# State-space groups of a hybrid decoder step: outputs stored from the token-major buffer, convolution taps moved between the decay products, one low weight part made ahead of the state product

## The chip, the cores and the metric

The kernel runs on one core of one Trainium2 chip. The metric is device time in microseconds (us), the median of several runs. TensorE (PE) multiplies matrices, VectorE (DVE) and ScalarE (ACT) work elementwise and can read PSUM, GpSimd (POOL) works elementwise on SBUF, and SyncE (SP) and ACT issue DMAs on queues of their own. The engines run side by side, each its own instructions in order, and meet only in semaphores.

## What is computed

One layer of a decoder for a prompt of 1024 tokens and 8 sample tokens (1032 columns, `NT`; `T` is 1024, `NB` is 8). Every product with a weight matrix is wanted in full fp32 precision. The part that matters here is the state-space mixer, cut from the reference:

```python
xbc, ssm_buf_new = causal_dwconv(xbc, ssm_buf, ssm_conv_w)        # 4 taps
xbc = jax.nn.silu(xbc + ssm_conv_b).astype(f32)
xs_, Bm, Cm = split_cols(xbc, (SSM_DINNER, SSM_BC, SSM_BC))
...
y_b, ssm_S_new = ssd_chunked(xs_, dt, A, Bm, Cm, ssm_S)           # decay products, states of 8 groups
y_b = y_b + ssm_D[:, None] * xs_                                  # the skip product
y_b = y_b.reshape(Bsz, L, SSM_DINNER) * jax.nn.silu(z)
y_b = rmsnorm(y_b.reshape(Bsz, L, SSM_GROUPS, SSM_DINNER // SSM_GROUPS), ...)
merged = sigmoid(gate_a) * (o_a @ w_gdn_up) + sigmoid(gate_b) * (y_b @ w_ssm_up)
```

## The kernel before

The program is written out by hand for each engine; the order of the instructions and every semaphore wait stand in the source. It runs in stages: setup, eight heads of the delta-rule mixer, their gates, eight groups of the state-space mixer (from 1410 us to 2281 us of the profiled span), the projections that merge both, cross-attention and the MLP.

**Weights.** A projection is split in parts that PE takes at its fast rate. A slab is 1024 x 128 of a weight matrix. SP loads it, ACT makes its rounded high part (`high_weights`, L1468, tile `whe`), POOL the low rest (`low_weights`, L2785, tile `wle`, in place of the slab), and PE does three matmuls for each block, L941 to L943 (high by high, high by low, low by high). There are two slots; a slab is loaded once PE is through with the one before the last.

**The state-space groups.** A group has 256 channels of x, in two tiles of 128, its own B and C, and a gate z. While group g is scanned, the six slabs of group g+1 (B, x0, x1, C, z0, z1) are projected in pieces, called fills. PE's order within a group is: transposes of the tail rows (`rw`, L1176), a fill of 24 matmuls, transposes of B (L1181), 24, transposes of x into four PSUM banks (`tx0` to `tx3`, L1186), 48, the tail's transposes (`t8`, L1191), the products of B and C (`cb0`, `cb1`, L1194), 72, then eight chunks c=0..7 of 128 tokens, each with a state update (`su`, L1204), an output (`y`, L1212, and L1216, which needs the state that DVE updated in the chunk before) and a fill of 24. Then come the final state (L1227), 24, the sample tokens' products (L1233), 48, a norm sum (`n8`, L1239), and the transposes of the finished output (`to0` to `to3`, L1244). The second half of the 48 behind `tx` is the first that needs the low part of the second slab (index 7 in `low_weights`).

PSUM banks 3 to 7 go round: a product may start once the bank's last user has read it. `t8` takes the bank after `tb1`, and `cb0` and `cb1` take the banks of `tx0` and `tx1`.

**DVE** in a group: small copies; per bank `tx` three products (L2375): x by dt into `xdt`, x by decayed dt into `xdd`, x by D, the skip product, into `yt`; small products; the two gates of z (`mix` 4 and 5, L2333); the copy of `t8` (L2394); the masks of `cb` (L2399); three decay products `weights(0..2)` (L2407); the chunks, the fourth product `weights(3)` in chunk 3; the sample tokens' states (from L2464); the norm; and at the end the finished output out of PSUM (L2490). Between these lie the convolutions for group g+1, four channel tiles (units) of four taps: the table `BESIDE_S` says after which chunk which (unit, tap) is done. Tap 0 is one instruction (L1992), each other tap two (L1996 for the prompt, L1998 for the samples). "mix0" to "mix3" (L2327) end a unit.

**POOL** makes the low parts of index 7 to 12 and between them multiplies the sample states by their decay (`ssd`, L2856, two instructions), which DVE needs at L2464. Index 7 is made for the slab behind `tx`, index 10 for the one from chunk 5 on, 12 for group g+2's first.

**ACT** in a group: rows and their six small stores (L1790, L1791), evacuations of projected pieces (L1717, L1720), B's copy, the stores of group g-1 (`stores`: two of sample states, L1751, and two of the output, L1756), the decay exponentials (`decays`, L1765 and L1769), the high parts, tanh, squares, norm scales (L1838).

**The output buffer.** `yo` holds the finished output of a group, two tiles of 128 x 1032, and lies over `xdt` and the head of `xdd`. So the next group's products L2375 wait until both stores have landed (`yb_stored`):

## Time and profile before

| | |
|---|---|
| runs | 3840.22 us median of 3 (3839.23 to 3844.23) |
| the profiled execution | 3847.61 us, its span 3845.8 us |
| granted TensorE clock, mean over the span | 0.939 of full speed |
| PE busy | 3496.4 us (91%) |
| DVE busy | 1728.4 us (45%) |
| ACT busy | 977.9 us (25%) |
| POOL busy | 977.0 us (25%) |
| chain that ended last, by engine | PE 67%, issue 15%, DVE 9%, POOL 3%, ACT 3%, DMA 3% |

The shares are means over stages with different limits. In the state-space groups DVE is nearly as full as PE. A group takes about 112 us, and groups 1 to 5 run alike to a tenth of a us, so one group (from 1652.57 us, where PE begins `cb0` of group 2, to the same place of group 3 at 1764.95 us) is read below for all. Times that are written "T+x" count from that place.

### The profile page before, as it was taken

How to read it: one execution, taken by the hardware profiler on the slowest of the kernel's cores; microseconds unless marked ns; L12 is line 12 of the kernel's file. 1: busy time of each engine (PE TensorE's matmuls, PEld its weight loads, DVE VectorE, ACT ScalarE, POOL GpSimd, SP SyncE). 2: the span in 40 equal slices, each digit the busy share in tenths (PEclk: the TensorE clock that was granted, in tenths of full speed). 3: DMA queues.
4: the chain of work that ended last, by engine and by line, in shares of the span. 5: the costliest groups of instructions: out<-in, count | busy, mean ns of one | idle time of the engine just before them, and what ended most of it. 6: DMA issues, size and time to landing. Idle time of an engine off the chain costs nothing.

```text
span 3845.8 us, 55485 instructions
## 1 busy us (share of the span) xinstructions
PE 3496.4 (91%) x21535; PEld 3256.2 (85%) x21535; DVE 1728.4 (45%) x2696; ACT 977.9 (25%) x2173; POOL 977.0 (25%) x437
## 2 busy tenths in 40 slices
PE   6899999899799999999998759999978999999998
PEld 5889988888799898888888746667955999999998
DVE  4665665555410057877777741121044232314143
ACT  4332333332221134334434410011132110101010
POOL 3222232213212121111111100000422444444442
PEclk8999999999899999999999879999977999999999
DMA  3111011111032323222222343113311111111111
GB/s 116 46 46 29 27 39 45 39 39 29 11 122 77 91 57 82 55 83 77 80 81 78 95 159 106 44 49 90 124 62 69 44 50 44 48 46 48 45 49 62
DMA packets 330329, 248.37 MB, mean 65 GB/s; under 512 B 11172, under 2 KB 309741, under 8 KB 330149
## 3 DMA queue, kind: packets, MB, share of 16 engines
q1 hardware_dynamic: 295230, 211.29, 18.8%
q10 hardware_dynamic: 34992, 35.58, 2.7%
q8 instruction: 76, 1.25, 0.1%
q14 instruction: 31, 0.25, 0.0%
HBM read 200.52 MB, written 46.78 MB: 64 GB/s over the span
## 4 chain that ended last, share of the span: by engine, by line
PE 67%; issue 15%; DVE 9%; POOL 3%; ACT 3%; DMA 3%; ACTq 0%; SPq 0%; DVEq 0%; POOLq 0%
PE psum L923 9%; PE psum L1327 8%; PE psum L1329 8%; PE psum L1328 8%; PE psum L941 6%; PE psum L942 6%; PE psum L943 6%; PE psum L1057 3%; PE psum L1065 2%; PE psum L1069 2%; POOL wle L2785 1%; PE psum L1358 1%; DVE arena L1996 1%; PE psum L1377 1%; PE psum L1295 1%
## 5 line engine op out<-in xcount | busy, mean ns | idle before, releaser
L941 PE MATMUL psum<-xh,whe 128*128 128x344 f32 x2304 | 788.8, 342 | 43.5 <-POOL wle L2785 40.0
L942 PE MATMUL psum<-xl,whe 128*128 128x344 f32 x2304 | 755.7, 328 | 0.0
L943 PE MATMUL psum<-xh,wle 128*128 128x344 f32 x2304 | 753.0, 327 | 0.0
L2785 POOL TENSOR_TENSOR wle<-slab,whe 128x1024 fp32r<-128x1024 f32 x104 | 255.9, 2461 | 1406.8 <-ACT whe L1468 1386.5
L941 PEld LDWEIGHTS psum<-xh,whe 128*128 128x128 f32 x2304 | 453.0, 197 | 49.5 <-issue 34.5
L2876 POOL TENSOR_SCALAR wparts<-slab 128x1024 fp32r<-128x1024 f32 x80 | 221.8, 2773 | 969.0 <-POOLq L68 969.0
L942 PEld LDWEIGHTS psum<-xl,whe 128*128 128x128 f32 x2304 | 452.0, 196 | 0.5
L943 PEld LDWEIGHTS psum<-xh,wle 128*128 128x128 f32 x2304 | 450.1, 195 | 0.0
L1327 PE MATMUL psum<-at,wparts 128*128 128x344 f32 x960 | 308.9, 322 | 9.7 <-DVE r L2696 5.2
L1329 PE MATMUL psum<-at,wparts 128*128 128x344 f32 x960 | 307.5, 320 | 0.0
L1328 PE MATMUL psum<-xlow,wparts 128*128 128x344 f32 x960 | 307.0, 320 | 0.0
L923 PE MATMUL psum<-arena,slab 128*128 128x344 f32 x768 | 228.9, 460 | 26.3 <-DMA arena<-d_yb 18.2
L1327 PE MATMUL psum<-hB,wparts 128*128 128x344 f32 x768 | 245.6, 320 | 0.0
L1328 PE MATMUL psum<-r,wparts 128*128 128x344 f32 x768 | 245.4, 320 | 0.0
L1329 PE MATMUL psum<-hB,wparts 128*128 128x344 f32 x768 | 244.9, 319 | 0.0
L923 PEld LDWEIGHTS psum<-arena,slab 128*128 128x128 f32 x768 | 148.4, 194 | 105.0 <-issue 31.1
L2877 POOL TENSOR_TENSOR wparts<-slab,wparts 128x1024 fp32r<-128x1024 f32 x80 | 207.6, 2595 | 6.7
L1434 ACT ACTIVATE arena<-psum 128x512 f32<-128x512 f32 (+5 forms) x226 | 104.9, 478 | 376.6 <-PE psum L1057 250.9
L1327 PEld LDWEIGHTS psum<-at,wparts 128*128 128x128 f32 x960 | 181.6, 189 | 11.4 <-DVE r L2696 6.2
L1329 PEld LDWEIGHTS psum<-at,wparts 128*128 128x128 f32 x960 | 181.6, 189 | 0.0
L1328 PEld LDWEIGHTS psum<-xlow,wparts 128*128 128x128 f32 x960 | 180.8, 188 | 0.0
L2814 POOL TENSOR_TENSOR arena<-arena,tables 128x1024 f32<-128x1024 f32 x56 | 140.5, 2516 | 154.4 <-POOLq L68 154.4
(402 smaller groups left out, 6241.4 us busy)
## 6 DMA issues: line engine op xcount, KB each, us to landing
slab<-in_w_in_dram SPq DMA_DIRECT2D x96, 512.0 KB, 4.0
arena<-d_rows SPq DMA_DIRECT2D x40, 512.0 KB, 5.2
slab<-in_w_ff_up_dram SPq DMA_DIRECT2D x32, 512.0 KB, 4.1
slab<-in_w_ff_down_dram SPq DMA_DIRECT2D x32, 512.0 KB, 4.2
out_dram<-arena ACTq DMA_DIRECT2D x24, 512.0 KB, 3.3
d_yb<-arena ACTq DMA_DIRECT2D x16, 516.0 KB, 5.3
arena<-in_state_ssm_dram SPq DMA_DIRECT2D x16, 512.0 KB, 6.4
slab<-in_w_ssm_up_dram SPq DMA_DIRECT2D x16, 512.0 KB, 4.1
```

The source lines that it names most:

```text
L923: mm = pe.matmul(psum[:, n, 0:GW], slabv[(base + u) % 2][:, k, :], src[:, k, n * GW:(n + 1) * GW], start=(k == 0 and u not in join), stop= ...
L941: pe.matmul(out, w_hi, a_hi, start=(k == 0), stop=False)
L942: pe.matmul(out, w_hi, a_lo, start=False, stop=False)
L943: mm = pe.matmul(out, w_lo, a_hi, start=False, stop=(k == KT - 1))
L1057: pe.matmul(cols(bk, i), cols(aml[L % 2], 4 * j + i), cols(Y, 4 * j + i), start=True, stop=True) for i in range(4)))
L1327: pe.matmul(out, w_hi, x_hi, start=(k == 0), stop=False)
L1328: pe.matmul(out, w_hi, x_lo, start=False, stop=False)
L1329: mm = pe.matmul(out, w_lo, x_hi, start=False, stop=(k == KT - 1))
L2785: pool.tensor_tensor(rounded(wle[slot]), slab[slot][:, :], whe[slot], ALU.subtract).then_inc(wlo_ready, 1)
L2814: pool.tensor_tensor(aml[L % 2].rearrange("p (c i) -> p c i", c=NC), amat.rearrange("p (c i) -> p c i", c=NC), per_chunk(cols(lvl, L), NC) ...
L2876: do(pool.tensor_scalar(rounded(wh[slot]), slab[slot][:, :], 1.0, None, ALU.mult))
L2877: pool.tensor_tensor(rounded(wl[slot]), slab[slot][:, :], wh[slot], ALU.subtract).then_inc(w_split, 1)
```

## The change

Four edits in the state-space groups.

1. The finished output is no longer written to `yo` but back into `yt`, out of whose transposes it comes; in `yt` a tile's tokens lie in four pieces of 256. The eight sample columns get two small buffers, `yo8`. Each tile is stored by two DMAs instead of one: 128 x 4 pieces of 1 KB, and 128 rows of 32 bytes. `yb_stored` counts 64 a group instead of 32.
2. Nothing overlaps `xdt` any more, so the products into `xdt` and `xdd` do not wait for `yb_stored`. The skip products into `yt` do; they are moved behind the copy of `t8`, and with them the release of the four `tx` banks.
3. `BESIDE_S`: unit 0's taps move from chunks 0 and 1 to the decay products, and units 1 and 2 are spread anew.
4. POOL makes the low part of index 10 before the state product, not after it.

```diff
-        yo = [arena[:, cut[0] - 4 * T + q * NT:cut[0] - 4 * T + (q + 1) * NT] for q in range(2)]
...
-        yt = carve(2 * T)
+        yt = carve(2 * T + 2 * NB)
+        yo8 = [yt[:, 2 * T + q * NB:2 * T + (q + 1) * NB] for q in range(2)]
...
                 act.wait_ge(yb_ready, g + 1)
                 for q in range(2):
-                    act.dma_start(d_yb[bass.ds(2 * g + q, 1)].rearrange("o p t -> p (o t)"), yo[q]
+                    tile = d_yb[bass.ds(2 * g + q, 1)].rearrange("o p t -> p (o t)")
+                    act.dma_start(tile[:, 0:T].rearrange("p (c t) -> p c t", c=4),
+                                  yt[:, 0:2 * T].rearrange("p (c s t) -> p c s t", c=4, s=2)[:, :, q, :]
                                   ).then_inc(yb_stored, 16)
+                    act.dma_start(tile[:, T:NT], yo8[q]).then_inc(yb_stored, 16)
...
-            BESIDE_S = {"scan0": [(0, 0), (0, 1)], "scan1": [(0, 2), (0, 3)], "scan2": [(1, 0), (1, 1)],
-                        "scan3": [(1, 2), (1, 3), "mix0"], "scan4": [(2, 0), (2, 1)], "scan5": [(2, 2), (2, 3), "mix1"],
-                        "scan7": [(3, 0), (3, 1), (3, 2), (3, 3), "mix2"], "end": ["mix3"]}
+            BESIDE_S = {"weights0": [(0, 0)], "weights1": [(0, 1)], "weights2": [(0, 2), (0, 3)],
+                        "scan0": [(1, 0)], "scan1": [(1, 1)], "scan2": [(1, 2)],
+                        "scan3": [(1, 3), "mix0"], "scan4": [(2, 0)], "scan5": [(2, 1), (2, 2), "mix1"],
+                        "scan6": [(2, 3)], "scan7": [(3, 0), (3, 1), (3, 2), (3, 3), "mix2"], "end": ["mix3"]}
...
-                wait(dve, yb_stored, 32 * g)
                 for j in range(4):
                     bk = got(G, f"tx{j}", g).rearrange("p (c r e) -> p c r e", c=2, r=HPG)
-                    for t, dst in ((dt, xdt), (dtd, xdd), (None, yt)):
...
-                    give(G, f"tx{j}", ins)
+                    for t, dst in ((dt, xdt), (dtd, xdd)):
...
                 dve.sem_inc(bc8_ready, 1)
+                wait(dve, yb_stored, 64 * g)
+                for j in range(4):
+                    bk = got(G, f"tx{j}", g).rearrange("p (c r e) -> p c r e", c=2, r=HPG)
+                    give(G, f"tx{j}", dve.tensor_tensor(by_pair(yt, j), bk, skip, ALU.mult))
...
                     dve.tensor_tensor(m, m, per_chunk(cbm[:, q * 2 * P:(q + 1) * 2 * P], HPG), ALU.mult
                                       ).then_inc(ml_ready, 1)
+                    beside(f"weights{q}")
...
-                        ins = dve.tensor_scalar(yo[q][:, 2 * P * p:2 * P * (p + 1)], bk[:, 2 * P * q:2 * P * (q + 1)],
+                        ins = dve.tensor_scalar(yt[:, 512 * p + 2 * P * q:512 * p + 2 * P * (q + 1)], bk[:, 2 * P * q:2 * P * (q + 1)],
                                                 snw[:, q:q + 1], None, ALU.mult)
...
-                if more:
-                    low_weights((6 * g, W_SSM + 7))
-                for index in range(8, 10):
+                for index in range(7, 11):
                     if more:
                         low_weights((6 * g, W_SSM + index))
                 pool.wait_ge(shx_ready, g + 1)
...
-                for index in range(10, 12 + then):
+                for index in range(11, 12 + then):
```

What moves is shown at three places, within the loop over groups 1 to 5. First DVE, from the copy of `t8` to the first state update of the scan, before (L2399 masks `cb`, L2407 is a decay product, L2420 the first state):

```order
L2394 COPY tables<-psum 8x256 [waits bank_full5]
L2399 TENSOR_TENSOR arena<-psum,triu 128x512 [waits bank_taken5,bank_full6]
...
L2399 TENSOR_TENSOR arena<-psum,triu 128x512 [waits bank_full7]
...
L2407 TENSOR_TENSOR arena<-arena 128x1024 [waits sdec_exp]
...
L2420 COPY tables<-psum 128x256 [waits bank_taken3,bank_taken4,bank_taken7,bank_full5,bank_taken6,ecs_ready]
```

and with the change (L2398 is the copy, L2404 the skip products, L2407 masks `cb`, L2415 a decay product, L1996, L2000 and L2002 taps, L2429 the first state):

```order
L2398 COPY tables<-psum 8x256 [waits bank_full5]
...
L2404 ISA [waits bank_full6,yb_stored]
L2404 TENSOR_TENSOR arena<-psum,dcol 128x512
L2404 TENSOR_TENSOR arena<-psum,dcol 128x512 [waits bank_full7]
...
L2407 TENSOR_TENSOR arena<-psum,triu 128x512 [waits bank_full6]
...
L2415 TENSOR_TENSOR arena<-arena 128x1024 [waits sdec_exp]
...
L1996 TENSOR_SCALAR arena<-arena,tables 128x1032 [waits proj_taken]
...
L2000 SCALAR_TENSOR_TENSOR arena<-arena,tables 128x1024
L2002 SCALAR_TENSOR_TENSOR arena<-tables,arena 128x8
...
L2429 COPY tables<-psum 128x256 [waits bank_taken3,bank_taken4,bank_taken7,bank_full5,bank_taken6,ecs_ready]
```

The four skip products stand between the copy and the masks, and behind each decay product stand taps of unit 0. Second ACT, at the stores of the group before, before and with the change (L1765 and L1768 begin the decay exponentials, which stand ahead of the high part of index 7):

```order
L1751 DMA out_dram<-arena 128x8x128 [waits y8sq_ready]
L1751 DMA out_dram<-arena 128x8x128
L1756 DMA d_yb<-arena 128x1032 [waits yb_ready]
L1756 DMA d_yb<-arena 128x1032
L1765 ACTIVATE arena<-arena,shs 128x128 [waits csb_loaded0,shs_ready]
```

```order
L1751 DMA out_dram<-arena 128x8x128 [waits y8sq_ready]
L1751 DMA out_dram<-arena 128x8x128
L1757 DMA d_yb<-arena 128x4x256 [waits yb_ready]
L1760 DMA d_yb<-arena 128x8
L1757 DMA d_yb<-arena 128x4x256
L1760 DMA d_yb<-arena 128x8
L1768 ACTIVATE arena<-arena,shs 128x128 [waits csb_loaded0,shs_ready]
```

Four issues stand where two did. Third POOL, from the low part of index 9 to that of index 11, before and with the change (L2785 and L2794 are low parts, L2856 and L2863 the state products):

```order
L2785 TENSOR_TENSOR wle_54<-slab,whe_52 128x1024 [waits whi_ready]
...
L2856 TENSOR_TENSOR arena<-arena,tables 128x1024 [waits ssd_loaded]
L2856 TENSOR_TENSOR arena<-arena,tables 128x1024
...
L2785 TENSOR_TENSOR wle_53<-slab,whe_51 128x1024 [waits whi_ready]
...
L2785 TENSOR_TENSOR wle_54<-slab,whe_52 128x1024 [waits whi_ready]
```

```order
L2794 TENSOR_TENSOR wle_54<-slab,whe_52 128x1024 [waits whi_ready]
...
L2794 TENSOR_TENSOR wle_53<-slab,whe_51 128x1024 [waits whi_ready]
...
L2863 TENSOR_TENSOR arena<-arena,tables 128x1024 [waits ssd_loaded]
L2863 TENSOR_TENSOR arena<-arena,tables 128x1024
...
L2794 TENSOR_TENSOR wle_54<-slab,whe_52 128x1024 [waits whi_ready]
```

The two state products now stand behind the low part of index 10. PE's order is the same in both.

## Rows read from the trace of the kernel before

**Rows 1.** Busy time by stretch: T to `n8`, `n8` to the next T.

```profile
core 0: us, PE busy (x) PEld busy (x) DVE busy (x) ACT busy (x) POOL busy (x), PEclk, DMA share, GB/s
1652.57:1735.31 82.74, 77.88 (x498) 75.89 (x497) 69.27 (x103) 26.54 (x59) 16.83 (x7) 0.96 0.19 52
1735.31:1764.95 29.64, 25.08 (x147) 24.51 (x147) 16.06 (x36) 18.02 (x41) 2.35 (x1) 0.83 0.49 143
```

**Rows 2.** PE in order of time: start, us, line, out<-in, [idle before <-releaser].

```profile
1646.08 0.65 PE L941 MATMUL psum<-xh,whe 128*128 128x344 f32 x1 [3.48 <-POOL wle L2785]
...
1652.57 1.95 PE L1194 MATMUL psum<-arena 128*128 128x128 f32 x16
...
1682.28 0.59 PE L1204 MATMUL psum<-arena 128*128 128x256 f32 x2
...
1735.31 0.61 PE L1239 MATMUL psum<-tables,ones 128*128 128x8 f32 x4 [0.80 <-DVE tables L2477]
...
1764.95 1.95 PE L1194 MATMUL psum<-arena 128*128 128x128 f32 x16
```

**Rows 3.** Waits from 1400 to 2300 us: total us, times, longest.

```profile
DVE arena L2375 <- DMA d_yb<-arena: 76.9, 7, 11.7
...
PE psum L1216 <- DVE tables L2426: 28.6, 15, 3.8
```

**Rows 4.** ACT in order of time, the output's stores and the decay exponentials.

```profile
1636.03 2.53 ACTq L1756 DMA_DIRECT2D d_yb<-arena  x2
1638.68 2.45 ACT L1765 ACTIVATE arena<-arena,shs 128x128 f32<-128x128 f32 x8 [2.74 <-issue]
```

**Rows 5.** The output's stores, L1756: issue time min/median/max in ns, and landing.

```profile
L1756 ACTq DMA_DIRECT2D d_yb<-arena x16: 352/1236/1382, 1524.4 to 2277.8; - x16
...
DMA to landing us min/median/max: 2.7/5.3/5.9
```

**Rows 6.** POOL in order of time: index 7, index 9, state products, index 10.

```profile
1643.59 2.36 POOL L2785 TENSOR_TENSOR wle<-slab,whe 128x1024 fp32r<-128x1024 f32 x1 [31.89 <-ACT whe L1468]
...
1672.46 2.40 POOL L2785 TENSOR_TENSOR wle<-slab,whe 128x1024 fp32r<-128x1024 f32 x1 [16.02 <-ACT whe L1468]
1674.82 4.92 POOL L2856 TENSOR_TENSOR arena<-arena,tables 128x1024 f32<-128x1024 f32 x2
...
1684.04 2.40 POOL L2785 TENSOR_TENSOR wle<-slab,whe 128x1024 fp32r<-128x1024 f32 x1 [4.30 <-ACT whe L1468]
```

**Rows 7.** The state products, L2856: ns min/median/max, first and last start.

```profile
L2856 POOL TENSOR_TENSOR arena<-arena,tables x16: 1897/2088/2880, 1451.6 to 2207.1; 128x1024 f32<-128x1024 f32 x16
```

**Rows 8.** The taps in the state-space groups: ns min/median/max, first and last start.

```profile
L1992 DVE TENSOR_SCALAR arena<-arena,tables x32: 816/818/820, 1354.3 to 2163.4; 128x1032 f32<-128x1032 f32 x32
...
L1996 DVE SCALAR_TENSOR_TENSOR arena<-arena,tables x96: 1279/1285/3452, 1355.2 to 2167.1; 128x1024 f32<-128x1024 f32 x96
...
L1998 DVE SCALAR_TENSOR_TENSOR arena<-tables,arena x96: 211/222/2379, 1356.4 to 2168.3; 128x8 f32<-128x8 f32 x96
```

**Rows 9.** DVE in order of time: skip product, mixes, copy, states, sample states.

```profile
1649.30 0.68 DVE L2375 TENSOR_TENSOR arena<-psum,dcol 128x512 f32<-128x512 f32 x1
...
1650.53 2.38 DVE L2333 SCALAR_TENSOR_TENSOR arena<-arena 128x1032 f32<-128x1032 f32 x2
...
1653.30 0.41 DVE L2394 COPY tables<-psum 8x256 f32<-8x256 f32 x1
...
1666.41 0.42 DVE L2420 COPY tables<-psum 128x256 f32<-128x256 f32 x1 [6.62 <-PE psum L1204]
...
1687.69 0.42 DVE L2423 TENSOR_TENSOR tables<-tables,shs 128x256 f32<-128x256 f32 x1
...
1696.19 0.43 DVE L2423 TENSOR_TENSOR tables<-tables,shs 128x256 f32<-128x256 f32 x1 [0.23 <-DVE arena L2327]
...
1722.55 1.89 DVE L2467 TENSOR_TENSOR arena<-arena 128x512 f32<-128x512 f32 x1
```

**Rows 10.** PE's wait in group 0, chunk 5; the stretch behind it, columns as in Rows 1.

```profile
1473.54 0.91 PE L1216 MATMUL psum<-tables,arena 128*128 128x256 f32 x2 [1.56 <-DVE tables L2426]
...
1473.90:1477.30 3.40, 3.40 (x14) 3.20 (x13) 3.26 (x6) 0.10 (x2) 0.00 (x0) 0.50 1.10 235
```

More of the change, by code:

```diff
@@ L754, in body @@
                     upb_slab(0, 0, 0)
-                    sp.wait_ge(yb_stored, 32 * SG_N // 2)
+                    sp.wait_ge(yb_stored, 64 * SG_N // 2)
                     sp.wait_ge(proj_full, 3 * W_UPB)
@@ L787, in _ @@
             sp.wait_ge(phase_done, 20)
-            sp.wait_ge(yb_stored, 32 * SG_N)
+            sp.wait_ge(yb_stored, 64 * SG_N)
             sp.dma_start(ybv[1], d_yb[KT:2 * KT].rearrange("k p t -> p k t")).then_inc(yb_loaded[1], 16)
@@ L1850, in _ @@
             stores(SG_N - 1)
-            for s_ in (ssd_stored, stf_stored, yb_stored):
+            for s_ in (ssd_stored, stf_stored):
                 act.wait_ge(s_, 32 * SG_N)
+            act.wait_ge(yb_stored, 64 * SG_N)
             act.wait_ge(srw_stored, 96 * SG_N)
@@ L2369, in body, with by_pair @@
                     [P, 2, HPG, HD])
-                wait(dve, yb_stored, 32 * g)
+                def by_pair(t, j):
+                    return t[:, 512 * j:512 * (j + 1)].rearrange("p (c r e) -> p c r e", c=2, r=HPG)
                 for j in range(4):
                     bk = got(G, f"tx{j}", g).rearrange("p (c r e) -> p c r e", c=2, r=HPG)
-                    for t, dst in ((dt, xdt), (dtd, xdd), (None, yt)):
-                        ins = dve.tensor_tensor(
-                            dst[:, 512 * j:512 * (j + 1)].rearrange("p (c r e) -> p c r e", c=2, r=HPG), bk,
-                            skip if t is None else
-                            t[:, 2 * j:2 * j + 2, :].unsqueeze(3).broadcast_to([P, 2, HPG, HD]), ALU.mult)
-                    give(G, f"tx{j}", ins)
+                    for t, dst in ((dt, xdt), (dtd, xdd)):
+                        dve.tensor_tensor(by_pair(dst, j), bk,
+                                          t[:, 2 * j:2 * j + 2, :].unsqueeze(3).broadcast_to([P, 2, HPG, HD]), ALU.mult)
                 dve.wait_ge(shx_ready, g + 1)
@@ L2484, in body @@
                 for q in range(2):
-                    dve.scalar_tensor_tensor(out=yo[q][:, T:NT], in0=y8[:, q * NB:(q + 1) * NB], scalar=snw[:, q:q + 1],
+                    dve.scalar_tensor_tensor(out=yo8[q], in0=y8[:, q * NB:(q + 1) * NB], scalar=snw[:, q:q + 1],
                                              in1=r8[:, NB:2 * NB], op0=ALU.mult, op1=ALU.mult)
```

## The prediction

> **What bounds the kernel now.** I read one group, because groups 1 to 5 run alike, and first its two stretches. From T to the norm sum `n8` PE is busy 77.88 of 82.74 us and DVE 69.27; from `n8` to the next T, PE 25.08 of 29.64 and DVE 16.06 [rows 1]. So there is little to win anywhere, and the reader should look for what fills the last few us of each stretch.
>
> In the first stretch PE's waits are for DVE: L1216 waits for the updated state 15 times, 28.6 us in all [rows 3], 28.6 / 7 = some 4 us a group. They start in the middle of the scan, since DVE begins with a reserve: it stands idle for 6.62 us before the first state of the scan [rows 9] and loses that reserve to taps and collisions with POOL. Thus DVE sets the end of this stretch, PE only its beginning.
>
> In the second stretch PE waits 3.48 us for the low part of index 7 at 1646.08 [rows 2]. POOL made it from 1643.59, after 31.89 us of idleness [rows 6], so POOL was waiting for ACT's high part. ACT comes from the output's stores at 1636.03 and the decay exponentials behind them at 1638.68 [rows 4]. That chain, `n8`, norm, ACT's stores, decays, high part, low part, PE, sets the second stretch, and any time added to ACT's stores is added to the group.
>
> The largest wait that the change names, DVE for the landed stores, 76.9 us in 7 waits, 11.0 each [rows 3], lies on neither chain. It ends before DVE's skip products and mixes at 1649.30 and 1650.53, and behind these DVE is idle for the 6.62 us above [rows 9]. Taking it away is worth nothing by itself.
>
> **Stores.** Per group ACT issues four DMAs in place of two. The two of before took 2.53 us together [rows 4]; one costs 1.24 us at the median and 0.35 at the least [rows 5], and 2.53 less two of 1.24 leaves under 0.1 between two. Two more therefore cost 2 x (0.35 + 0.1) = 0.9 to 2 x (1.24 + 0.1) = 2.7. The two sample stores are small, which speaks for the low end; the queue before them is not empty, which speaks against it. I take 1.25, near the low end. This lies on the path at the six joints of groups 0 to 6; at the seventh, group 7 has no fills and waits for other loads.
>
> One page speaks of the sample rows, 32 bytes for each partition: the Trainium skill, "DMA: Bandwidth & Descriptors", in its section on the specifications, says that a transfer under 512 bytes is done as read-modify-write. No row shows such a store. By that the landing would be later, not the issue.
>
> **The wait that is left.** The skip products still wait for the stores. The last issue ends at about 1638.56 + 1.25 = 1639.8, and a store lands 5.3 us after at the median and 5.9 at most [rows 5], so at about T-7. DVE comes to the skip products at about T+0.7. Some 7 us cover it; were landing 8 us longer, the wait would be back.
>
> **Mixes.** Without the wait DVE makes the two z mixes (2.38 us [rows 9]) up to 11 us earlier than 1650.53, in the time in which POOL makes index 7, 1643.59 plus 1.25. Operations of POOL and of DVE that read SBUF do hold each other up: a tap takes 1.28 us, and up to 3.45 in a collision [rows 8], a state product 2.09, and up to 2.88 [rows 7]. The low part can be held from 0 to the one mix of 1.2 us; I take 0.6, between none and the 0.8 of the state product. The second stretch then grows by 1.25 + 0.6 = 1.85 us (bounds 0.9 and 3.9), and six of them make **11.1 us**.
>
> **Skip products.** They now stand behind the copy of `t8`, and the banks that `cb0` and `cb1` take come free only with them. PE must wait there for a copy of 0.41 and a product of 0.68 [rows 9], 1.1 us if they follow each other at once, 1.9 with a hand-over as at `n8`, 0.80 [rows 2]. I take 1.5. From here T+x for the changed kernel counts from where PE is ready for `cb0`, the end of `t8`. The hole costs only if PE was the later of the two afterwards.
>
> **DVE up to the scan.** Before, DVE was ready for the first state at 1666.41 - 6.62 = 1659.8, T+7.2. It now gets four skip products, 2.7, and unit 0's taps, 0.82 + 3 x (1.28 + 0.22) = 5.3 [rows 8], less about 0.5, since the copy no longer waits for the mixes: T+14.7. PE, at T+13.8 before, comes with the hole at T+15.3. The 6.62 us cover the taps but for 0.6 us. The price of the taps holds if POOL lets them alone, and POOL is idle for 16.02 us before 1672.46 [rows 6], from T+3.9 to T+19.9.
>
> **The scan.** DVE reached the state of chunk 3 at 1687.69, T+35.1, though PE had its product ready at 1682.28 + 0.59 [rows 2, 9]. With unit 0's taps gone from chunks 0 and 1, DVE comes with PE: 1682.28 + 0.59 - 1652.57 + 1.5 = T+31.8, a lead of 3.3 us. In chunk 3 it needs 1696.19 - 1687.69 = 8.5 us [rows 9], now one tap less, 7.0. But POOL's order is changed, and this decides the stretch: index 10, which came at 1684.04 once its high part was there [rows 6], starts now at T+31.5+1.5 = T+33.0, and the two state products, which were done by T+27.2, come right behind it, until T+33.0 + 2.4 + 2 x 2.09 = T+39.6. That covers all taps and the mix of chunk 3. Each collision costs a tap up to 3.45 - 1.28 = 2.17 [rows 8]; I take two, 4.3 us, for three POOL operations. Then DVE is at chunk 4 at T+31.8+7.0+4.3 = T+43.1, where it was at 1696.19, T+43.6. Of the lead of 3.3 us, 0.5 is left.
>
> By the Trainium skill, "SBUF — State Buffer", section "SBUF: two separate sides", the port pair that DVE shares with GpSimd is locked for a whole instruction by whichever starts first. The trace agrees where DVE reads SBUF, 3.45 against 1.28 [rows 8]. By the rule alone all three operations could block DVE, 2.4 + 4.2 = 6.6 us, and the stretch would be 2.3 us longer than by the 4.3.
>
> From chunk 4 to `n8` DVE's work is as before, a step moved from chunk 4 to chunk 6. Index 12 follows PE, which is now earlier against DVE, and meets unit 3's taps (up to 2.17) rather than a sample product (1.89 against 0.69 alone, 1.2 [rows 9]; the 0.69 is the skip product's row, of the same width): +0.7. The first stretch changes by -0.5 + 0.7 = **+0.2 us** (bounds: -1.3 with one collision less than two, +2.0 with one more); seven make 1.4.
>
> **End.** At the last group the two more issues lie before the last landing: 0.7 us at the least price of 0.35 each (up to 2.5 at the median's).
>
> **Sum.** 7 x 0.2 + 6 x 1.85 + 0.7 = **+13.2 us**. On the profiled execution, 3847.61, that gives 3860.8. It lies 7.4 above the median of the runs, 3840.22; from that the time is 3853.4, and I say **3853 us**, slower.
>
> **Rivals.**
> - *DVE keeps its lead.* If POOL costs chunk 3 under 1 us in place of 4.3 (index 10 done before the taps begin, state products between them), DVE carries the 3.3 us to `n8`. With the issues at their least: 7 x (-3.3) + 6 x 0.9 + 0.7 = -17.0, **3823 us**, faster. For it speaks that the whole of the waits at L1216, 28.6 us, is there to be taken; against it that most of DVE's work in chunk 3 reads SBUF and that POOL is busy for 6.6 us on end there. It decides from a first stretch of some 2.1 us less. Chance 0.18.
> - *Both cancel.* Issues at 0.9, mixes out of POOL's way, first stretch -0.5: 7 x (-0.5) + 6 x 0.9 + 0.7 = +2.6, **3843 us**, no change. For it: the small stores may find the queue open. Chance 0.24.
> - *The hole drops the clock.* In group 0 a wait of 1.56 us of PE is followed by 3.4 us at a granted clock of 0.50 [rows 10], the lower level, which costs half of it, 1.7 us. A hole of 1.5 at `cb0` may do the same, and DVE's cover of 0.6 before the scan is then turned into waiting: 7 x 1.7 on top, +25, **3865 us**. Against it: the first stretch of group 2 holds some 4 us of PE's waits for DVE and still has a mean clock of 0.96 [rows 1], so such a wait need not do it. Chance 0.10.
> - *The wait only moves.* If the stores land so late that the skip products wait, `cb0` waits with them, and each us past the cover of 7 costs a us: with 8 us longer landing some 7 x 1 more, 3860. Chance 0.02.
>
> The forecast itself has 0.46.
>
> **How the numbers follow.** A measurement of this kernel can tell about 0.2%, 7.7 us, from no change. Faster 0.18 (the first rival), same 0.24, slower 0.58 (forecast, clock, moved wait). The range goes from 3829, where part of the first rival is left out, to 3869, which takes in the clock and the issues near their upper bound; about 0.2 is left out. The likeliest case by itself, slower, has 3847 to 3862.
>
> **What would show it.** ACT: four issues of together 3.5 to 4.1 us at L1757 and L1760, and index 7 on POOL 1.3 to 1.9 us later after `n8`. PE: a wait of about 1.5 before `cb0`, the half clock behind it or not; 3.48 at the low part grown to 5. DVE: no wait at the `xdt` products, none at the skip products, at chunk 3 near T+31.8, then taps of 3.4 us beside POOL, chunk 4 near T+43. If chunk 4 comes at T+40, the first rival is right; if the second stretch grows by under 1 us, the second.

## The result and the profile after

The changed kernel takes 3855.88 us (median of 7 runs, 3852.95 to 3858.71), the kernel before 3844.14 us in the runs beside them (7 runs, 3839.23 to 3851.84). The ratio is 1.0031 with a 95% interval of 1.0020 to 1.0043: some 12 us slower (8 to 17). The forecast was +13 us and 3853.

The stretches from T to `n8` and from `n8` to the next T, of the same two groups as in [rows 1], with the columns of those rows (us, busy time of PE, PE's loads, DVE, ACT, POOL, granted clock, DMA share, GB/s):

```profile
1654.61:1735.17 80.56, 76.48 (x496) 74.48 (x497) 68.17 (x102) 24.63 (x56) 18.05 (x7) 0.98 0.22 58
1735.17:1768.18 33.01, 25.05 (x146) 23.67 (x146) 17.30 (x37) 19.80 (x44) 2.78 (x2) 0.84 0.42 117
```

The first stretch looks 2.2 us shorter and the second 3.4 us longer than in [rows 1], but T has moved: PE now waits at it. PE in order of time shows that wait, and the one ahead of it, which answers to the 3.48 us of [rows 2]:

```profile
1645.94 0.65 PE L941 MATMUL psum<-xh,whe 128*128 128x344 f32 x1 [5.51 <-POOL wle L2794]
...
1654.61 2.05 PE L1194 MATMUL psum<-arena 128*128 128x128 f32 x16 [1.62 <-DVE arena L2404]
...
1684.43 0.59 PE L1204 MATMUL psum<-arena 128*128 128x256 f32 x2
...
1735.17 0.61 PE L1239 MATMUL psum<-tables,ones 128*128 128x8 f32 x4 [2.87 <-DVE tables L2486]
...
1768.18 1.05 PE L1194 MATMUL psum<-arena 128*128 128x128 f32 x7 [1.61 <-DVE arena L2404]
```

PE waits 5.51 instead of 3.48 us at index 7, and 1.62 us before `cb0` (L1194, released by the skip products L2404) where it did not wait at all. As in the prediction, I therefore count from the place where PE is ready for `cb0`, the end of `t8`: 1654.61 - 1.62 = 1652.99 here. "First" is from there to `n8`, "second" from `n8` to the next such place. Before, group 2 has 82.58 and 29.80; after, 82.18 and 31.39.

The waits from 1400 to 2300 us (total us, times, longest): first one of the kernel before, then those of the changed kernel that answer to [rows 3] and the new ones:

```profile
PE psum L941 <- POOL wle L2785: 17.7, 6, 3.5
```

```profile
PE psum L941 <- POOL wle L2794: 31.7, 6, 5.5
...
PE psum L1194 <- DVE arena L2404: 21.8, 8, 10.7
...
PE psum L1216 <- DVE tables L2435: 8.9, 8, 4.2
...
DVE arena L2404 <- DMA d_yb<-arena: 5.3, 1, 5.3
```

DVE's 76.9 us of waiting for the stores [rows 3] are down to one wait of 5.3. PE's waits at L1216 have fallen from 28.6 to 8.9 us. In their place stand the 21.8 at `cb0`, and 14 us more at index 7 (17.7 before, in as many waits). ACT shows where these 14 come from:

```profile
1633.85 1.26 ACTq L1757 DMA_DIRECT2D d_yb<-arena  x1
1635.27 1.23 ACTq L1760 DMA_DIRECT2D d_yb<-arena  x1
1636.65 1.10 ACTq L1757 DMA_DIRECT2D d_yb<-arena  x1
1637.91 0.53 ACTq L1760 DMA_DIRECT2D d_yb<-arena  x1
1638.56 2.45 ACT L1768 ACTIVATE arena<-arena,shs 128x128 f32<-128x128 f32 x8 [4.80 <-issue]
```

From the first store to the decay exponentials it is 1638.56 - 1633.85 = 4.71 us, against 2.65 before [rows 4]: +2.06 for two issues of 4 KB each, of which the first (1.23) takes as long as those of 512 KB (1.26 and 1.10). POOL (index 7, index 10, state products, index 12) and DVE behind it:

```profile
1643.46 2.35 POOL L2794 TENSOR_TENSOR wle<-slab,whe 128x1024 fp32r<-128x1024 f32 x1 [33.95 <-ACT whe L1468]
...
1686.19 2.41 POOL L2794 TENSOR_TENSOR wle<-slab,whe 128x1024 fp32r<-128x1024 f32 x1 [9.18 <-ACT whe L1468]
1688.55 4.93 POOL L2863 TENSOR_TENSOR arena<-arena,tables 128x1024 f32<-128x1024 f32 x2
...
1720.85 2.90 POOL L2794 TENSOR_TENSOR wle<-slab,whe 128x1024 fp32r<-128x1024 f32 x1 [13.76 <-ACT whe L1468]
```

```profile
1640.79 2.38 DVE L2337 SCALAR_TENSOR_TENSOR arena<-arena 128x1032 f32<-128x1032 f32 x2
...
1653.03 0.41 DVE L2398 COPY tables<-psum 8x256 f32<-8x256 f32 x1 [9.59 <-PE psum L1191]
1653.86 2.48 DVE L2404 TENSOR_TENSOR arena<-psum,dcol 128x512 f32<-128x512 f32 x4 [0.42 <-DVE tables L2398]
...
1668.57 0.42 DVE L2429 COPY tables<-psum 128x256 f32<-128x256 f32 x1 [2.06 <-PE psum L1204]
...
1685.12 0.43 DVE L2432 TENSOR_TENSOR tables<-tables,shs 128x256 f32<-128x256 f32 x1 [1.58 <-issue]
...
1686.39 0.42 DVE L2440 TENSOR_TENSOR tables<-psum,tables 128x256 f32<-128x256 f32 x1 [0.39 <-PE psum L1216]
1686.73 0.41 DVE L2443 TENSOR_TENSOR arena<-arena,psum 128x256 f32<-128x256 f32 x1
1687.17 1.71 DVE L2447 TENSOR_TENSOR arena<-arena,tables 128x256 f32<-128x256 f32 x1
...
1689.99 1.72 DVE L2415 TENSOR_TENSOR arena<-arena 128x1024 f32<-128x1024 f32 x1 [0.24 <-DVE arena L2453]
1691.64 2.92 DVE L2000 SCALAR_TENSOR_TENSOR arena<-arena,tables 128x1024 f32<-128x1024 f32 x1
...
1696.06 0.42 DVE L2432 TENSOR_TENSOR tables<-tables,shs 128x256 f32<-128x256 f32 x1 [0.23 <-DVE arena L2331]
...
1722.49 1.81 DVE L2476 TENSOR_TENSOR arena<-arena 128x512 f32<-128x512 f32 x1
```

Read from the top. The mixes (L2337) are over at 1643.17, just before POOL begins index 7 at 1643.46: they don't meet in this joint. DVE then idles 9.59 us until `t8` is there, and only behind it come the four skip products. DVE still waits for PE before the first state (2.06 us), so unit 0's taps are covered. It is at the state of chunk 3 at 1685.12, T+32.1, and POOL's three operations run from 1686.19 to 1693.48. Three of DVE's instructions are held up by them: 1.71 where the same form takes 0.42, 1.72 where 1.23, 2.92 where 1.28, together 3.4 us. Chunk 4 begins at 1696.06, T+43.1.

### The profile page after: what moved, and what is told of

It is laid out like the page before. It is cut to its first block, busy times and chain, and to the rows that moved or that the text cites. A ratio compares the mean times of both kernels' runs of the same rounds, so it can differ in the third digit from the quotient of the medians.

```text
span 3853.4 us, 55530 instructions
## 1 busy us (share of the span) xinstructions
PE 3491.6 (91%) x21535; PEld 3247.1 (84%) x21535; DVE 1717.3 (45%) x2696; ACT 977.0 (25%) x2173; POOL 987.8 (26%) x437
## 3 DMA queue, kind: packets, MB, share of 16 engines
q8 instruction: 76, 1.25, 0.1%
## 4 chain that ended last, share of the span: by engine, by line
PE 68%; issue 15%; DVE 8%; POOL 3%; ACT 3%; DMA 2%; ACTq 1%; DVEq 0%; POOLq 0%; SPq 0%
PE psum L923 9%; PE psum L1327 8%; PE psum L1329 8%; PE psum L1328 8%; PE psum L941 6%; PE psum L942 6%; PE psum L943 6%; PE psum L1057 2%; PE psum L1065 2%; PE psum L1069 2%; POOL wle L2794 2%; PE psum L1377 1%; PE psum L1358 1%; PE psum L1295 1%; PE psum L1386 1%
## 5 line engine op out<-in xcount | busy, mean ns | idle before, releaser
L2794 POOL TENSOR_TENSOR wle<-slab,whe 128x1024 fp32r<-128x1024 f32 x104 | 266.5, 2562 | 1404.9 <-ACT whe L1468 1384.5
L923 PE MATMUL psum<-arena,slab 128*128 128x344 f32 x768 | 228.0, 459 | 27.4 <-DMA arena<-d_yb 19.3
```

The source lines that it names most:

```text
L923: mm = pe.matmul(psum[:, n, 0:GW], slabv[(base + u) % 2][:, k, :], src[:, k, n * GW:(n + 1) * GW], start=(k == 0 and u not in join), stop= ...
L2794: pool.tensor_tensor(rounded(wle[slot]), slab[slot][:, :], whe[slot], ALU.subtract).then_inc(wlo_ready, 1)
```

## Experiments

All medians below have the kernel before beside them on the same chip, and the ratio is to it; the chip is not the same for all rows, so rows are compared by their ratios. The two columns of stretches are worked out from PE's rows of the timeline of each kernel: "first" is the mean of groups 0 to 6, "second" of the six joints. The last three columns are for group 2 (T is the end of `t8`; the last is from `n8` of group 1 to POOL's start of index 7).

| kernel | median us | ratio, 95% interval | first | second | chunk 3 | chunk 4 | `n8` to index 7 |
|---|---|---|---|---|---|---|---|
| before | 3844.14 | | 82.5 | 29.3 | T+35.0 | T+43.5 | 20.5 |
| changed | 3855.88 | 1.0031 (1.0020 to 1.0043) | 81.9 | 31.5 | T+32.1 | T+43.1 | 22.5 |
| tails_late | 3844.01 | 1.0000 (0.9991 to 1.0009) | 81.9 | 29.8 | T+32.1 | T+43.1 | 20.6 |
| skip_before_t8 | 3843.77 | 1.0004 (0.9996 to 1.0013) | 80.0 | 32.1 | T+30.2 | T+41.2 | 22.5 |
| pool_old | 3841.33 | 0.9998 (0.9989 to 1.0007) | 79.9 | 31.7 | T+32.4 | T+40.9 | 22.9 |
| three | 3819.99 | 0.9944 (0.9931 to 0.9956) | 78.2 | 30.1 | T+30.6 | T+39.0 | 20.6 |
| table_old | 3873.26 | 1.0076 (1.0063 to 1.0090) | 84.7 | 31.0 | T+32.5 | T+44.5 | 22.5 |
| table_alone | 3810.08 | 0.9916 (0.9901 to 0.9931) | 78.2 | 28.9 | T+30.6 | T+39.1 | 20.5 |
| before_high_first | 3812.37 | 0.9931 (0.9915 to 0.9946) | 82.9 | 24.1 | T+35.0 | T+43.5 | 13.8 |
| high_first | 3787.87 | 0.9861 (0.9846 to 0.9876) | 78.4 | 24.1 | T+30.9 | T+39.4 | 13.9 |
| table_high_first | 3785.09 | 0.9846 (0.9833 to 0.9860) | 78.2 | 24.2 | T+30.9 | T+39.1 | 13.8 |
| tails_first | 3849.07 | 1.0023 (1.0014 to 1.0032) | 81.9 | 30.4 | T+32.1 | T+43.1 | 21.7 |
| states_late | 3829.03 | 0.9958 (0.9941 to 0.9974) | 81.9 | 26.8 | T+32.1 | T+43.1 | 19.3 |

The theory: the change loses at three places, each by itself. ACT's two more issues lengthen the second stretch one for one; the hole at `cb0` delays the state products for which DVE waits; and POOL's new order eats the lead that the new table gives DVE. The rivals each say that one of these is hidden.

### The small stores later

```diff
                     act.dma_start(tile[:, 0:T].rearrange("p (c t) -> p c t", c=4),
...
-                    act.dma_start(tile[:, T:NT], yo8[q]).then_inc(yb_stored, 16)
...
                     high_weights((6 * g, W_SSM + 7))
+                if not first:
+                    tails(g - 1)
```

> The changed kernel with the two small stores (the 8 sample columns of each tile) issued behind the high part of index 7 instead of ahead of the decay exponentials; all else as changed. Theory (the two more issues lie one for one on the path from n8 to PE's low part of index 7): the stores of the large pieces take about 2.6 us on ACT again, index 7 on POOL starts 2.0 us sooner after n8 (20.5 instead of 22.5), PE's wait for it falls from 5.3 to 3.3 us, the second stretch from about 31.5 to 29.4; six of these are -12.5 us, so the time comes to that of the kernel before (ratio to it 1.000). Rival (something else, the slab's load or the half clock behind the wait, holds PE there): the low part comes sooner but the second stretch shrinks by less than 0.7 us, ratio 1.002 to 1.003.

Index 7 starts 1.9 us sooner, the second stretch is 1.7 us shorter, and the time is that of the kernel before. The first stretch doesn't move by 0.1. The wait at index 7, over six joints:

```profile
PE psum L941 <- POOL wle L2802: 21.9, 6, 3.9
```

So the two issues lie on the path nearly one for one, and six joints give 10 us. The joint is still 0.6 us longer than before: index 7 now begins while the mixes run, and POOL takes 3.06 to 3.11 us for it in four of the six joints, where it took 2.35. In group 7 `cb0` waits 12.6 us for the last landing in place of 10.7, at no cost: the group takes 77.1 us, as under the change (77.2), since PE waits for a load behind it.

### The skip products ahead of `t8`

```diff
-                give(G, "t8", dve.tensor_copy(bc8, got(G, "t8", g)[0:NB, 0:2 * P]))
...
                 wait(dve, yb_stored, 64 * g)
                 for j in range(4):
...
+                give(G, "t8", dve.tensor_copy(bc8, got(G, "t8", g)[0:NB, 0:2 * P]))
```

> The changed kernel with the wait for the landed stores and the four skip products moved ahead of the copy of t8, into DVE's idle time of 9.6 us there; all else as changed. Theory (PE's hole of 1.62 us at cb0 delays the state products for which DVE then waits up to chunk 3, and DVE carries that delay to n8): the hole goes, DVE is at chunk 3 some 1.6 us sooner after the end of t8 (T+30.5 rather than T+32.1), its loss to POOL in chunk 3 stays near 3.9 us, and the first stretch shrinks by 1.2 to 1.6 us, seven times -8 to -11 us against the changed kernel (ratio to before 1.0002 to 1.001). Rival (DVE and POOL set the first stretch, the hole is free): the first stretch shrinks by under 0.4 us, ratio 1.002 to 1.004.

DVE in this kernel, skip products and copy of `t8`:

```profile
1641.96 2.48 DVE L2401 TENSOR_TENSOR arena<-psum,dcol 128x512 f32<-128x512 f32 x4 [0.30 <-DVE tables L2396]
1648.25 0.41 DVE L2402 COPY tables<-psum 8x256 f32<-8x256 f32 x1 [3.81 <-PE psum L1191]
```

The skip products don't wait for the stores (0.30 us idle, released by DVE itself), stand in idle time, and PE goes from `t8` to `cb0` without a hole. The first stretch is 1.8 us shorter, chunk 3 and chunk 4 1.9 us sooner. The theory holds: what the hole cost PE, DVE carried to `n8`. Of the 12.9 us of seven groups, 3.8 come back in the second stretch, which grew by 0.6 us with index 7 as late as before. Its granted clock is 0.84 in all six joints there, while under the change it runs from 0.80 to 0.95; why it settles lower is left open.

### POOL's order as before

```diff
-                for index in range(7, 11):
+                for index in range(7, 10):
...
-                for index in range(11, 12 + then):
+                for index in range(10, 12 + then):
```

> The changed kernel with POOL's old order (state products ahead of the low part of index 10); all else as changed. Theory (the lead of 3.3 us that DVE has at chunk 3 is eaten there because index 10 and both state products lie together): the state products fall into chunks 1 and 2, where DVE waits 3.0 and 1.6 us for PE anyway, chunk 3 loses at most the one collision with index 10, 2.1 instead of 3.9 us, and chunk 4 begins near T+41.3 instead of T+43.2; the first stretch shrinks by 1.5 to 2, seven times -10 to -14 us against the changed kernel (ratio to before 0.9995 to 1.0005). Rival (the products only collide elsewhere: with taps of chunks 1 and 2 by 2 us that no idle time takes up): first stretch within 0.5 us of the changed kernel, ratio 1.002 to 1.004.

POOL's state products and index 10, and DVE in chunk 3:

```profile
1672.30 4.92 POOL L2863 TENSOR_TENSOR arena<-arena,tables 128x1024 f32<-128x1024 f32 x2
1681.52 2.42 POOL L2794 TENSOR_TENSOR wle<-slab,whe 128x1024 fp32r<-128x1024 f32 x1 [4.30 <-ACT whe L1468]
```

```profile
1682.51 1.72 DVE L2447 TENSOR_TENSOR arena<-arena,tables 128x256 f32<-128x256 f32 x1
...
1685.34 1.23 DVE L2415 TENSOR_TENSOR arena<-arena 128x1024 f32<-128x1024 f32 x1 [0.24 <-DVE arena L2453]
1686.48 1.28 DVE L2000 SCALAR_TENSOR_TENSOR arena<-arena,tables 128x1024 f32<-128x1024 f32 x1
...
1689.27 0.43 DVE L2432 TENSOR_TENSOR tables<-tables,shs 128x256 f32<-128x256 f32 x1 [0.23 <-DVE arena L2331]
```

Chunk 3 has one collision (1.72 for 0.42), its decay product and its tap take 1.23 and 1.28 as alone. DVE is at chunk 4 at T+40.9, and the first stretch is 1.9 us shorter. The state products delay chunk 2 by some 2 us (it comes at T+28.9 and not T+26.9), but the 1.58 us that DVE idles ahead of chunk 3 in the changed kernel take most of this up: chunk 3 comes only 0.3 us later. So the fourth edit, by itself, loses 2 us a group. The first rival of the prediction, that DVE keeps its lead, is what this order gives.

### The three together

The three edits above in one kernel.

> All three edits together: small stores behind index 7's high part, skip products ahead of the copy of t8, POOL's old order. Theory: they act at three places one after the other and add up: the second stretch -2.1, the first -1.2 to -1.6 and -1.5 to -2: 6 x -2.1 + 7 x -3.1 = -34 us against the changed kernel, ratio to before near 0.994. Rival (the first stretch has one floor, the sample tokens' states and unit 3 behind the last chunk, so that its two gains don't add): -12.5 and 7 x -1.7, -24 us, ratio 0.997.

First 78.2, second 30.1, 0.9944: they add up, -3.7 a group in the first stretch, against -1.8 and -1.9. All three losses are shown, and they are separate. It is also faster than the kernel before.

### The table alone, and the change without it

In the first the new table, with `beside(f"weights{q}")` behind the decay product, is the only edit to the kernel before. In the second the changed kernel has the old table.

> The kernel before with the new table of taps alone (unit 0 beside the decay products); stores, waits and POOL's order as before. Theory (the gain in the first stretch comes from the taps in the 6.62 us of DVE's idle time before the scan, for which the free xdt isn't needed, and nothing else of the change is worth anything): DVE is ready for the first state at T+12.5, still ahead of PE at T+13.8, carries its lead of 3.3 us past chunk 3, and the first stretch falls from 82.7 to some 78.4 us as with POOL's old order under the change; the second stays at 29.3. Seven times -4.3 is -30 us, ratio 0.992. Rival (the taps find their room only because DVE no longer waits for the stores): DVE comes late to the scan, the first stretch shrinks by under 1.5 us, ratio 0.997 or more.

> The changed kernel with the old table of taps (unit 0 in chunks 0 and 1); all else as changed. Theory (DVE's earlier arrival at chunk 3 comes from the table alone): DVE idles 5 us and more before the first state, comes to chunk 3 at T+34 or later rather than T+32.1, and the stretch from the end of t8 to n8 grows by 1.5 to 2.5 us over the changed kernel's 82.1, the second stays near 31.5: 7 x 2 = +14 us, ratio 1.006 to 1.008. Rival (the earlier arrival comes from DVE's free start without the wait for the stores): stretch within 0.5 us, ratio 1.003.

The table alone gives 0.9916, and the change without it 1.0076: all that the change has to gain lies in its third edit. With the table alone DVE still waits for the landed stores ahead of `xdt`, and the taps fit into the idle time before the scan nevertheless (first state at T+13.7, as before). `pool_old` differs from `table_alone` only in edits 1 and 2, and is 31 us slower: 1.7 us a group in the first stretch (the hole) and 2.8 at a joint (the issues and a lower clock).

One part of my theory fell. Without the table DVE is at chunk 3 at T+32.5, not at T+34 or later: the earlier arrival there isn't the table's alone. Under POOL's new order the collisions with the state products and with index 10, which had delayed chunks 1 and 2, are moved behind it, and the price is paid in chunk 3 (12.0 us to chunk 4, 11.0 with the new table).

### The high part of index 7 first

If ACT's chain sets the second stretch, the high part ahead of the stores should take the stores off the path, however many there are.

```diff
+                if more:
+                    high_weights((6 * g, W_SSM + 7))
                 if not first:
                     stores(g - 1)
                 act.wait_ge(shs_ready, g + 1)
                 decays(g, 0)
                 evac("tb")
-                if more:
-                    high_weights((6 * g, W_SSM + 7))
```

> The kernel before with one edit: the high part of index 7 ahead of the stores on ACT. Theory (the second stretch is set by ACT's chain up to index 7 whatever the first stretch does): the second stretch falls from 29.3 to some 24.2 us as it did with the new table; the first, set by DVE from chunk 3 on, may give back up to 2, since DVE's products now come later against PE. 6 x -5 and 7 x 0 to 2 is -16 to -30 us, ratio 0.992 to 0.996. Rival (DVE's wait for the stores becomes the bound where the table leaves DVE no room): first stretch +4, no gain in all, ratio 0.998 to 1.000.

> The changed kernel with the skip products ahead of the copy of t8, POOL's old order, and on ACT the high part of index 7 made ahead of the stores of the group before rather than behind stores and decay exponentials; all four stores stay together. Theory (the second stretch is set by ACT's chain up to index 7, so that with the high part first the number of issues no longer matters): PE's wait of 3.3 to 5.3 us for index 7 goes, with most of the half clock behind it; the second stretch falls from 31.5 to 25 to 27 us, the first stays near 78.2 or grows by up to 2 where ACT's later decay exponentials are waited for. Against the kernel before 7 x -4.3 and 6 x -3 is -48 us, ratio 0.987 (0.984 to 0.991). Rival (another wait takes its place, the slab or the landing of the stores at the skip products): second stretch 29 or more, ratio 0.993 to 0.995.

> The kernel before with the new table of taps, and the high part of index 7 ahead of the stores; stores, output buffer, DVE's wait for the stores ahead of xdt, and POOL's order as before. Theory (DVE's wait for the landed stores is worth nothing only as long as PE waits at index 7; take that wait away and the overlap of the output with xdt becomes the bound): PE is at the end of t8 some 5 to 6 us sooner, but DVE's products still begin when the stores have landed and end 6 to 8 us after PE is there, so that the first stretch gives back 3 to 5 us; in all 15 to 25 us slower than the kernel with the same order on ACT and the freed xdt, ratio to before 0.991 to 0.995. Rival (the wait for the stores is hidden even then): as fast as that kernel, within 5 us.

The second stretch falls to some 24.1 us in all three. Both stretches of `high_first` and then of `table_high_first`, columns as above (T to `n8`, `n8` to the next T):

```profile
1633.06:1711.42 78.36, 76.03 (x497) 74.42 (x497) 69.52 (x103) 27.56 (x61) 17.45 (x7) 0.98 0.26 69
1711.42:1735.57 24.15, 22.77 (x147) 21.65 (x147) 14.86 (x36) 16.67 (x39) 2.40 (x1) 0.93 0.44 130
```

```profile
1630.48:1708.76 78.28, 75.92 (x498) 74.31 (x497) 73.18 (x113) 26.54 (x59) 16.70 (x7) 0.98 0.26 70
1708.76:1732.86 24.10, 22.80 (x147) 21.61 (x147) 10.65 (x26) 18.04 (x41) 2.37 (x1) 0.93 0.40 125
```

and of the second kernel's waits from 1400 to 2300 us (total us, times, longest):

```profile
DVE arena L2376 <- DMA d_yb<-arena: 75.4, 7, 11.4
```

In the second stretch PE is busy for 22.8 us where it was 25.05 under the change, for the same 147 matmuls but one: the clock is 0.93 instead of 0.84. So a wait of 5.3 us at index 7 cost 7.4, the wait and some 2.2 us at the lower clock behind it. In the kernel before that wait is 17.7 / 6 = 2.95 us a joint, and `before_high_first`, where it is gone, has a second stretch shorter by 5.2: again some 2.2 us more than the wait.

My theory on the freed `xdt` fell. With PE no longer waiting, I expected DVE's wait for the stores, still 75.4 us in `table_high_first`, to become the bound. DVE does come late, its first state at T+18.0 instead of T+13.7 [rows 9]:

```profile
1648.68 0.42 DVE L2422 COPY tables<-psum 128x256 f32<-128x256 f32 x1
```

But it is on time again at chunk 2, T+27.4 against T+27.1 in `table_alone`: there DVE waits 2.95 us for PE in chunk 1, and this wait and some 1 us of shorter collisions and waits take the delay up. The first stretch stays at 78.2. So the first two edits are worth nothing even there: `table_high_first`, 3785.09 us, has neither of them, only the table and one move on ACT, and no kernel of this study is faster (`high_first`, 3787.87 us, lies within its noise).

### What an issue costs

```diff
                 for q in range(2):
                     tile = d_yb[bass.ds(2 * g + q, 1)].rearrange("o p t -> p (o t)")
+                    act.dma_start(tile[:, T:NT], yo8[q]).then_inc(yb_stored, 16)
+                for q in range(2):
+                    tile = d_yb[bass.ds(2 * g + q, 1)].rearrange("o p t -> p (o t)")
                     act.dma_start(tile[:, 0:T].rearrange("p (c t) -> p c t", c=4),
...
-                    act.dma_start(tile[:, T:NT], yo8[q]).then_inc(yb_stored, 16)
```

> The changed kernel with the two small stores (8 sample columns) issued ahead of the two large ones, at the same place; all else as changed. Under the change the four issues, large, small, large, small, take 4.7 us from the first to the decay exponentials, and the first small one takes 1.23 us, as long as a large one. Theory (an issue is held up by what stands in the queue ahead of it, so a small store behind a large one pays the large one's price): ahead of the large ones the small ones cost 0.35 to 0.55 us each, the four together 3.3 to 3.9 us, index 7 starts 0.9 to 1.4 us sooner after n8, six times -1 is -6 us, ratio 1.0015. Rival (an issue of 128 rows has its own price of about 1.2, the 0.53 of the last was chance): four take 4.5 or more, ratio 1.003.

ACT's issues in this kernel, the small ones (L1757) and the large ones (L1760), two in each row:

```profile
1632.99 2.54 ACTq L1757 DMA_DIRECT2D d_yb<-arena  x2
1635.69 0.99 ACTq L1760 DMA_DIRECT2D d_yb<-arena  x2
```

The four together take 3.7 us, as expected, and six joints give 6 us back; but the wrong two are cheap: the small ones in front take 2.54 us, and the large ones behind them 0.99. So their size doesn't set the price. What stands ahead of the four are two stores of sample states, so the next kernel issues these later, behind the high part of index 7.

```diff
             def stores(g):
-                act.wait_ge(y8sq_ready, g + 1)
-                for q in range(2):
-                    act.dma_start(s_out[:, bass.ds(2 * g + q, 1)].rearrange("p o b n -> p (o b) n"),
...
                     high_weights((6 * g, W_SSM + 7))
+                if not first:
+                    states(g - 1)
```

> The changed kernel with the two stores of sample states issued behind the high part of index 7, so that the four stores of the output stand first in ACT's queue; all else as changed. In the changed kernel the two state stores are issued in 0.41 and 0.47 us, the four behind them in 1.26, 1.23, 1.10 and 0.53; with the small ones first it was 1.25 and 1.13 for the small and 0.39 and 0.45 for the large, so size doesn't set the price. Theory (the price is set by what stands in the queue just ahead, and the state stores are what fills it): the first two output stores now cost 0.35 to 0.5 each, the four together with their steps at most 4.0 instead of 4.6 us, and with 1.2 us of state stores moved away index 7 starts 1.8 to 3 us sooner after n8 (19.5 to 20.7 instead of 22.5); ratio 0.999 to 1.000. Rival (the price belongs to the buffer or to the tensor that is stored, not to the queue): the four still take 4.6, only the 1.2 us of the state stores goes, index 7 at 21.3, ratio 1.001 to 1.002.

ACT in order of time, large stores L1752, small L1755, then the decay exponentials:

```profile
1631.65 0.41 ACTq L1752 DMA_DIRECT2D d_yb<-arena  x1
1632.21 0.40 ACTq L1755 DMA_DIRECT2D d_yb<-arena  x1
1632.79 0.82 ACTq L1752 DMA_DIRECT2D d_yb<-arena  x1
1633.76 0.45 ACTq L1755 DMA_DIRECT2D d_yb<-arena  x1
1634.33 2.45 ACT L1771 ACTIVATE arena<-arena,shs 128x128 f32<-128x128 f32 x8 [1.55 <-issue]
```

The same four issues, in the same order, now take 2.6 us in place of 4.6 (1631.65 to 1634.21, against 1633.85 to 1638.44). The price belongs to what stands ahead in the queue. That agrees with the Trainium skill, "Perfetto Trace Analysis", section "DMA Instruction — HWDGE (DVE, Sync)": the recorded time of an issue includes the wait for the descriptor generator and the making of the descriptors, and the page names the case of more descriptors than fit in their buffer; that a full buffer is what holds the two issues up no row here shows. Index 7 starts 3.2 us sooner, a little more than expected, and PE's wait there falls from 31.7 to 9.3 us in six:

```profile
PE psum L941 <- POOL wle L2800: 9.3, 6, 2.2
```

The second stretch shrinks by 4.7, more than the 3.7 us of waiting, because its clock rises as well (0.86 to 0.89, mean of the six). Group 7 gives 3.7 us back: `cb0` waits only 5.5 us there, but PE then waits 17.2 us for a load behind it (`xn` out of `d_yb`), where it was 9.1 under the change. SP issues that load 10.9 us after `t8` instead of 7.9, behind one that waits for the sample states' stores.

## Why the prediction was right, and where its terms were off

- **What bounds the kernel.** Right at both ends. The wait of 76.9 us was worth nothing; the chain over ACT's stores to index 7 set the second stretch (`tails_late`, `before_high_first`), DVE and POOL the first (`skip_before_t8`, `pool_old`).
- **Stores: mis-sized.** Taken as 1.25 us a joint, within 0.9 to 2.7, measured 2.06. I chose near the low end because the two added stores are small; the runs show that size doesn't enter, only the two state stores ahead in the queue. The sample rows of 32 bytes, for which the prediction thought of a later landing, land no later than the large pieces: 2.7 to 2.9 us after the issue in `states_late`, against 3.0 to 3.7.
- **Mixes: right in kind, mostly not met.** 0.6 us were taken for a collision with index 7. In four of the six joints there is none or hardly any (2.35 to 2.46 us on POOL): since the stores delay index 7 by 2 us, it begins 0.3 us behind the mixes' end in the joint shown. In the last two it takes 3.24 and 3.29. Where it comes sooner, in `tails_late`, it meets the mixes and takes 0.7 more, as predicted. Together the two terms were 1.85 where the joint grew by (188.9 - 175.5) / 6 = 2.2, so their errors nearly cancelled.
- **Skip products, DVE up to the scan.** The hole is 1.62 us (1.5 predicted), DVE waits 2.06 us before the first state (cover predicted 0.6): right in kind.
- **The scan.** Chunk 3 at T+32.1 (T+31.8 predicted), chunk 4 at T+43.1 (T+43.1). The loss was sized as two collisions of 2.17; it was three, 1.29 + 0.49 + 1.64 = 3.4, plus a wait of 0.39 for PE. Their sum was near (4.3 against 3.8), their form wasn't. On the Trainium skill's lock, "SBUF — State Buffer", section "SBUF: two separate sides": the first held instruction, L2447, ends at 1688.88, 0.3 us behind index 10 on POOL (1688.60), so it stood until POOL was done, as by the lock. But the 6.6 us that the rule would allow at most did not come: beside POOL's three operations DVE also ran instructions that read PSUM, at their usual length (0.42, 0.41 and, at 1689.07, 0.69 us).
- **Behind chunk 4.** The +0.7 for index 12 was wrong. It begins at 1720.85, when unit 3's taps are over (the last ends at 1720.4), and still meets a sample product (1.81 for 0.69), as before [rows 9]. The first stretch therefore changed by -0.4 in group 2 and by (573.1 - 577.6) / 7 = -0.6 in the mean, not +0.2: 7 groups give -4.5 where the sum had +1.4.
- **Group 7.** The sum had nothing for it, and it takes 77.2 us from `t8` to `n8` against 75.7, +1.5. Its skip products wait 5.35 us for the last landing, and `cb0` 10.67 us; behind `cb0` PE waits for a load:

```profile
2211.08 2.48 DVE L2404 TENSOR_TENSOR arena<-psum,dcol 128x512 f32<-128x512 f32 x4 [5.35 <-DMA d_yb<-arena]
...
2211.82 3.57 PE L1194 MATMUL psum<-arena 128*128 128x128 f32 x15 [10.67 <-DVE arena L2404]
...
2224.61 16.31 PE L923 MATMUL psum<-xn,slab 128*128 128x344 f32 x48 [9.07 <-DMA xn<-d_yb]
```

  This looks like the rival "the wait only moves", true in one group, but the wait at `cb0` isn't what costs: under `tails_late` it is 1.9 us longer and the group as long. What PE comes to is the load, 23.5 us after `t8` in both, 22.3 before. That gives 1.1 of the 1.5 us; and `table_alone`, with the old stores, takes 77.2 us there too, so the cause of the 1.5 us is left open.
- **End.** 0.7 us were taken for the two more issues ahead of the last landing. From `n8` of group 7 (2278.39) to PE's first product behind the load of the outputs (2303.26) it is 24.87 us, where it was 23.95 (2270.48 to 2294.43): +0.9. With the old stores it stays so in `table_alone` too (23.93), with the new ones it is 24.82 in `tails_late`.
- **Sum.** Traces: -4.5 + 13.4 + 1.5 + 0.9 = +11.3 us; predicted +13.2, measured 11.7 (8 to 17). The chains were the right ones, but that the sum came so near is in part luck: the first stretch was 0.8 us a group too high (5.9 in seven), the joint 0.4 too low (2.3 in six), and group 7's 1.5 was missing. That the hole would drop the clock didn't happen: the first stretch has 0.96 to 0.98, where it had 0.94 to 0.98 before.

## What to carry to other kernels

A freed buffer and a removed wait are worth what comes late behind them: here 77 us of waiting were worth nothing, while the two DMA issues that paid for the freed buffer lay on the one chain that bounded the stretch. Look first at what an in-order queue does ahead of the instruction that another engine waits for; moving that one instruction ahead of the stores was worth 27 us, and moving work into an engine's idle time, without the buffer change, 33. And an operation that is moved to be ready sooner should be asked whom it now stands beside: POOL's state products cost nothing where DVE was idle, and 2 us a group where it wasn't.

## What the runs showed of the hardware

- What an issue on ACT's queue takes, mostly 0.4 to 0.5 us or 1.1 to 1.3, depended on the two stores ahead of it and not on its own 4 KB or 512 KB: 1.26, 1.23, 1.10, 0.53 behind the state stores, 0.41, 0.40, 0.82, 0.45 without them.
- A wait of PE of 5.3 us at index 7 costs 7.4, and one of 2.95 us 5.2: both times some 2.2 us more go to the lower clock behind it (group 2's second stretch has 0.84 instead of 0.93). Behind the wait of 1.62 us at `cb0` in groups 1 to 5 the granted clock is 1.00 over the next 10 us, while behind 1.56 us in group 0 of the kernel before it is 0.50 [rows 10].
- A DVE instruction of 0.42 us on SBUF operands takes 1.71 when a POOL operation of 2.4 us runs, but two that read PSUM beside the same operation take their usual 0.42 and 0.41.
